# Second-norm tiles of a transformer layer transposed by DMA and squared in the feed-forward part, second-modulation sums moved, TensorE waits put inside matmuls

## The diff under test

- `xn2_transposes` and `take_xn2T` remain for tiles 4 to 7 of the feed-forward part (and 0 to 3 before it). From tile 8 on a DMA transposes the normalised tile out of the single buffer `xn2` straight into `xn2T` (`transpose_xn2`); at the last hidden step of a block VectorE modulates the next block's 8 x 512 columns in place (`modulate`).
- The squares of tiles 4 to 31 are taken in the feed-forward part from the reloaded tiles `xin`, two tiles at a time at hidden steps 1 and 10, each pair with its own Ln and Exp (`second_norm`). The load of the next `xres` and the loads of `xrs` wait for squares no longer.
- The column sums of the second modulation are spread over four key transposes' banks; those of the gate are taken at hidden step 6 of the first block, from a sum kept in `g2_bc`.
- Some waits of TensorE are carried by the first matmul or transpose after them (`pe.on`, `pe.free`) instead of standing as instructions ahead of its weight load.

```diff
 
+
+class Weights(Once):
+
+
+    def __init__(self, engine):
+        super().__init__(engine)
+        self.held = {}
+
+    def on(self, instruction, sem, value):
+
+        if value > max(self.reached.get(id(sem), 0), self.held.get(id(sem), 0)):
+            self.held[id(sem)] = value
+            instruction.wait_op(sem, value, "sem-ge")
+        return instruction
+
+    def free(self, instruction, before):
+
+        return instruction if before is None else self.on(instruction, before[0], before[1])
+
+
 class Pace:
...
+    def take(self, what, sem, value):
+
         b = self.turn[what]
-        if self.left[b] is not None:
-            engine.wait_ge(self.left[b][0], self.left[b][1])
-        self.left[b] = (sem, value)
-        return self.tensors[b]
+        before, self.left[b] = self.left[b], (sem, value)
+        return self.tensors[b], before
 
     def settle(self, engine, which):
...
@@ -498,7 +514,7 @@
             def load_xres(m):
                 sp.wait_ge(d_xs, 16 * m)
                 sp.wait_ge(s_castq[5], 1)
-                sp.wait_ge(s_x2sq, m)
+                sp.wait_ge(s_x2sq, min(m, 4))
                 e.dma_start(out=xres[:], in_=x_d[m * 128:(m + 1) * 128, :]).then_inc(d_xres, 16)
 
...
@@ -560,8 +576,9 @@
                 if it == 2:
 
                     sp.wait_ge(s_castq[7], 1)
+                    sp.wait_ge(s_vone, 3)
                     e.dma_start(out=g1_bc[:], in_=bmod_d[:, 2 * D:3 * D].partition_broadcast(128)).then_inc(d_g1, 16)
-                    e.dma_start(out=g2_bc[:], in_=bmod_d[:, 5 * D:6 * D].partition_broadcast(128)).then_inc(d_g2, 16)
+                    e.dma_start(out=g2_bc[0:1, :], in_=bmod_d[:, 5 * D:6 * D]).then_inc(d_g2, 16)
                 if 8 <= it < 18:
                     load_slab(it + 10)
...
@@ -580,17 +597,25 @@
                 sp.wait_ge(s_y, 2 * t + 2)
                 e.dma_start(out=out_d[t * 128:(t + 1) * 128, :], in_=xrs[t % 2][:]).then_inc(d_out[t % 2], 16)
 
+            def transpose_xn2(t):
+                nxt, tt = divmod(t, 4)
+                sp.wait_ge(s_pu, (nxt - 1) * NJ)
+                sp.wait_ge(s_xn2, t + 1)
+                e.dma_start_transpose(out=xn2T[nxt % 2][:, :, tt * 128:(tt + 1) * 128], in_=xn2[:]).then_inc(d_xn2T, 16)
+
             for blk in range(NB):
                 for tt in range(4):
                     t = 4 * blk + tt
                     if t >= 2:
                         sp.wait_ge(d_out[t % 2], 16 * (t // 2))
                     sp.wait_ge(d_xs, 16 * NT)
-                    sp.wait_ge(s_x2sq, NT)
                     e.dma_start(out=xrs[t % 2][:], in_=xs_d[t * 128:(t + 1) * 128, :]).then_inc(d_xrs[t % 2], 16)
                     if tt == 1 and blk + 1 < NB:
-                        load_xin(4 * blk + 6)
-                        load_xin(4 * blk + 7)
+                        for i in range(4):
+                            if blk >= 1:
+                                transpose_xn2(4 * blk + 4 + i)
+                            if i < 2:
+                                load_xin(4 * blk + 6 + i)
                     if tt == 2 and blk + 2 < NB:
                         load_xin(4 * blk + 8)
...
@@ -606,6 +631,7 @@
             e.dma_start(out=maskA[:], in_=maskA_d).then_inc(d_maskA, 16)
             e.memset(ones[:], 1.0).then_inc(s_vone, 1)
             e.memset(vcaug[:], 1.0).then_inc(s_vone, 1)
+            e.memset(g2_bc[:], 0.0).then_inc(s_vone, 1)
 
             def load_bias(i):
...
-                    mm = e.matmul(bank[:, 2 * b:2 * b + 2], stage[2][:, b * 128:(b + 1) * 128], ones[:, 0:2], start=True, stop=True)
+                for b in range(4 * q, 4 * q + 4):
+                    mm = e.matmul(bank[:, 384 + 2 * b:386 + 2 * b], stage[2][:, b * 128:(b + 1) * 128], ones[:, 0:2], start=True, stop=True)
                 mm.then_inc(s_col, 1)
 
-            def late_gate(h):
-
-                bank = banks.take(pe, ("gate", h), s_eM, h + 1)
+            def late_gate():
+
                 pe.wait_ge(s_acc, 24)
-                e.matmul(bank[:], ones[:], stage[2][:, h * 512:(h + 1) * 512], start=True, stop=True).then_inc(s_col, 1)
+                pe.wait_ge(s_oB, NT)
+                for h in range(2):
+                    e.matmul(pd[h], ones[:], g2_bc[:, h * 512:(h + 1) * 512], start=True, stop=True).then_inc(s_col, 1)
 
             def xn_transposes(p, h):
 
-                bank = bf(banks.take(pe, ("xnT", p, h), (s_eT0, s_eT1)[h], p + 1))
+                bank, before = banks.take(("xnT", p, h), (s_eT0, s_eT1)[h], p + 1)
                 pe.wait_ge(s_xn, 2 * p + 2)
                 pe.wait_ge(s_idb, 1)
                 for k in range(4):
                     for i in range(2):
-                        tr = e.transpose(bank[:, k * 256 + i * 128:k * 256 + (i + 1) * 128],
+                        tr = e.transpose(bf(bank)[:, k * 256 + i * 128:k * 256 + (i + 1) * 128],
                                          xn_bf[:, i, (4 * h + k) * 128:(4 * h + k + 1) * 128], idb[:])
+                        if k == 0 and i == 0:
+                            pe.free(tr, before)
                 tr.then_inc(s_T, 1)
 
             def chunk(x, c):
                 width = 256 if c == 1 else 512
                 c0 = (1280, 0, 1792, 256, 768)[c]
-                bank = banks.take(pe, ("chunk", x, c), s_eC, c_count(x, c))
+                bank, before = banks.take(("chunk", x, c), s_eC, c_count(x, c))
...
                 pe.wait_ge(s_eT0, x // 2 + 1)
                 pe.wait_ge(s_eT1, x // 2 + 1)
                 for k in range(8):
                     pe.wait_ge((s_castq if c in (0, 2) else s_castk)[k], 1)
                     mm = e.matmul(bank[:, 0:width], xnT[(x // 2) % 2][:, k, (x % 2) * 128:(x % 2 + 1) * 128],
                                   w_in[:, k, c0:c0 + width], start=(k == 0), stop=(k == 7))
+                    if k == 0:
+                        pe.free(mm, before)
                     if k == 3 and c != 1:
                         yield
                 mm.then_inc(s_C, 1)
                 yield
 
...
 
             def out_projection(m, h):
-                bank = banks.take(pe, ("out", m, h), s_x, 2 * m + h + 1)
+                bank, before = banks.take(("out", m, h), s_x, 2 * m + h + 1)
                 pe.wait_ge(s_emT, m + 1)
                 pe.wait_ge(s_fold, 8)
                 for k in range(8):
                     mm = e.matmul(bank[:], mT[:, k, :], w_out[:, k, h * 512:(h + 1) * 512], start=(k == 0), stop=(k == 7))
+                    if k == 0:
+                        pe.free(mm, before)
...
             def between(it):
                 x, xq, m = it, it - 1, it - LAG - 1
-                if it == 16:
-                    late_columns()
-                    yield
                 if 2 <= x < NX:
                     yield from chunk(x, 0)
                     yield from chunk(x, 1)
@@ -831,11 +870,6 @@
                     if 0 <= xq < NX:
                         key_transposes(xq)
                     yield
-                if it == 21:
-                    late_gate(0)
-                    yield
-                    late_gate(1)
-                    yield
                 if it % 2 and it < NX - 1:
                     xn_transposes((it + 1) // 2, 0)
...
@@ -860,22 +893,22 @@
                     for g in range(2):
                         rows = slice(64 * g, 64 * g + 64)
                         mm = e.matmul(dst[:, g * 512:(g + 1) * 512].rearrange("p (j i) -> p j i", j=4), k[rows], q[rows, 0:4, :], start=True, stop=True)
+                        if g == 0:
+                            pe.on(mm, s_P, G - 1)
                 else:
                     k = kTb[:, t % RK] if src == "tile" else kcTb[:, :, t * 128:(t + 1) * 128]
                     for pr in range(4):
                         for g in range(2):
                             rows = slice(64 * g, 64 * g + 64)
                             mm = e.matmul(dst[:, g * 512 + pr * 128:g * 512 + (pr + 1) * 128], k[rows, pr, :], q[rows, 4 + pr, :], start=True, stop=True)
+                            if pr == 0 and g == 0:
+                                pe.on(mm, s_P, G - 1)
                 mm.then_inc(s_S, 1)
 
             def values(G):
                 n, i, kind, src, t, extra = FLAT[G]
                 first = i == 0 if kind == "A" else i == NA[n]
                 last = i == (NA[n] - 1 if kind == "A" else len(SLOTS[n]) - 1)
-                if first and kind == "A":
-                    pe.wait_ge(s_oB, n)
-                elif first:
-                    pe.wait_ge(s_oA, n + 1)
                 if extra is None:
                     pe.wait_ge(s_P, G + 1)
                 else:
@@ -888,6 +921,10 @@
                     at = h if kind == "A" else HEADS_B.index(h)
                     mm = e.matmul(po[:, c0:c0 + 65], P[:, G % RP, at * 128:(at + 1) * 128], v[:, hv, 0:65],
                                   start=(first and h % 4 == 0), stop=last, skip_group_check=True)
```

(170 more changed lines are left out.)

11 lines of the change are left out of this document (removed).

## What the kernel has to compute

```python
# per batch element: x (4096, 1024), 8 + 8 heads of 64, FFN_HIDDEN = 2816
mod = (jax.nn.silu(c) @ w_mod[l] + b_mod[l])[:, None, :]
sh1, sc1, g1, sh2, sc2, g2 = jnp.split(mod, N_MOD, axis=-1)
h = _modulate(_rms_norm(x, norm1_g[l]), sh1, sc1)
...
x_new = x + g1 * _merge(o_a, o_b, on_a[l], on_b[l], w_out[l])
h2 = _modulate(_rms_norm(x_new, norm2_g[l]), sh2, sc2)      # h * (1 + scale) + shift
x_new = x_new + g2 * _swiglu(h2, w_gate[l], w_up[l], w_down[l])
...
def _swiglu(h, w_gate, w_up, w_down):
    return (jax.nn.silu(h @ w_gate) * (h @ w_up)) @ w_down
```

## Where the time went without the edit

| | before |
|---|---|
| time, median of 3 | 1841.78 us (1840.75 to 1842.15) |
| the profiled execution: time, span of its slowest core | 1843.31 us, 1841.8 us |
| spans of the 8 cores | 1830.8 to 1841.8 us |
| busy: PE, DVE, ACT | 1682.5 us (91%), 925.0 us (50%), 783.0 us (43%) |
| stretch 400 to 600 us (attention), busy | PE 174.94, DVE 156.59, ACT 162.51 us of 200 |
| stretch 910 to 935 us (first block), busy | PE 19.03, ACT 2.16 us of 25; DMA share 1.04 |
| stretch 1100 to 1400 us (feed-forward), busy | PE 298.47, DVE 95.31, ACT 31.64 us of 300; granted clock 1.00 |
| chain that ended last | PE 61%, ACT 16%, issue 9%, DVE 8%, DMA 6% |

### One profiled run, no edit

One profiled execution on the slowest core, in us unless ns is written; L12 is line 12 of the kernel. 1 busy time (PEld: TensorE's weight loads), 2 busy tenths in 40 slices (PEclk: granted clock), 3 DMA queues, 4 the chain that ended last, 5 costly groups with the idle time before them and its releaser, 6 DMA issues.

```text
span 1841.8 us, 31973 instructions; the slowest of 8 cores (1830.8 to 1841.8 us)
## 1 busy us (share of the span) xinstructions
PE 1682.5 (91%) x12313; PEld 844.2 (46%) x12538; DVE 925.0 (50%) x1673; ACT 783.0 (43%) x1352; POOL 54.8 (3%) x69
## 2 busy tenths in 40 slices
PE   5887888888888888887889999999999999999999
PEld 2444444454444544444444444444444444444444
DVE  1377788878867777775333332333323333233212
ACT  2467788878878888887420110101101011011010
POOL 0110000000000000010100000000000000000000
PEclk9898999999999999997999999999999999999999
DMA  9873233332235122149581202012021120210101
GB/s 276 284 186 105 84 118 119 118 115 88 73 88 108 66 73 73 50 106 191 116 173 53 85 1 105 33 46 91 2 102 36 46 84 10 92 46 23 69 0 69
DMA packets 60883, 165.83 MB, mean 90 GB/s; under 512 B 5440, under 2 KB 22464, under 8 KB 60736
## 3 DMA queue, kind: packets, MB, share of 16 engines
q1 hardware_dynamic: 43904, 144.04, 23.4%
q0 software_dynamic: 16832, 19.73, 7.7%
HBM read 149.92 MB, written 33.55 MB: 100 GB/s over the span
## 4 chain that ended last, share of the span: by engine, by line
PE 61%; ACT 16%; issue 9%; DVE 8%; DMA 6%; SPq 1%; ACTq 0%; DVEq 0%
PE p_po L964 16%; PE p_pss L946 16%; PE p_pss L941 16%; ACT t_P L1170 8%; PE p_fb L777 3%; PE p_fb L742 3%; DMA t_stage<-w_mod 1%; PE p_po L889 1%; DVE t_ms L1232 1%; PE p_pss L868 1%; ACT t_junk L977 1%; ACT t_sq L1025 1%; ACT t_junk L1053 1%; PE p_pss L698 1%; DVE t_P L1269 1%
## 5 line engine op out<-in xcount | busy, mean ns | idle before, releaser
L1184 ACT ACTIVATE t_sg<-p_pss 128x512 f32<-128x512 f32 x176 | 105.1, 597 | 783.4 <-PE p_pss L941 766.3
L1170 ACT ACTIVATE t_P<-p_pss 128x1024 bf16<-128x1024 f32 x378 | 378.7, 1017 | 115.9 <-PE p_pss L862 61.8
L946 PE MATMUL p_pss<-t_xn2T,t_wu 128*128 128x512 bf16 x1380 | 331.5, 380 | 7.3 <-DVE t_actT L1519 5.7
L941 PE MATMUL p_pss<-t_xn2T,t_wg 128*128 128x512 bf16 x1374 | 330.2, 380 | 1.8
L1519 DVE TENSOR_TENSOR t_actT<-p_pss,t_sg 128x512 bf16<-128x512 f32 x176 | 121.7, 691 | 411.0 <-PE p_pss L946 404.5
L964 PE MATMUL p_po<-t_wd,t_actT 128*128 128x512 bf16 x1381 | 303.8, 379 | 1.4
L742 PE MATMUL p_fb<-t_w_in_bf,t_xnT 128*128 128x512 bf16 (+1 forms) x1084 | 247.1, 360 | 13.1 <-issue 7.4
L946 PEld LDWEIGHTS p_pss<-t_xn2T,t_wu 128*128 128x128 bf16 x1408 | 138.0, 98 | 173.0 <-issue 7.8
L964 PEld LDWEIGHTS p_po<-t_wd,t_actT 128*128 128x128 bf16 x1408 | 137.7, 98 | 166.1
L941 PEld LDWEIGHTS p_pss<-t_xn2T,t_wg 128*128 128x128 bf16 x1408 | 136.7, 98 | 159.6 <-issue 1.0
L1529 DVE TENSOR_TENSOR t_tmp<-p_po,t_g_bc 128x512 f32<-128x512 f32 x64 | 44.3, 691 | 219.0 <-PE p_po L964 219.0
(11 more groups left out here) (153 smaller groups left out, 1471.3 us busy)
## 6 DMA issues: line engine op xcount, KB each, us to landing
t_stage<-w_mod SPq DMA_DIRECT2D x24, 1024.0 KB, 9.4
t_xt<-x SPq DMA_DIRECT2D x32, 512.0 KB, 5.3
t_xres<-x SPq DMA_DIRECT2D x32, 512.0 KB, 4.2
xs_scratch<-t_xres SPq DMA_DIRECT2D x32, 512.0 KB, 2.6
t_xin<-xs_scratch SPq DMA_DIRECT2D x32, 512.0 KB, 4.5
t_xrs<-xs_scratch SPq DMA_DIRECT2D x32, 512.0 KB, 3.8
out<-t_xrs SPq DMA_DIRECT2D x32, 512.0 KB, 2.6
t_wf<-w_in SPq DMA_DIRECT2D x8, 640.0 KB, 17.4
```

The lines of the kernel that those rows point to most:

```text
L941: mm = e.matmul(pg[J % 2], wg[g][:, k, jj * 128:(jj + 1) * 128], xn2T[blk % 2][:, k, :], start=(k == 0), stop=(k == 7))
L946: mm = e.matmul(pu[J % 2], wu[g][:, k, jj * 128:(jj + 1) * 128], xn2T[blk % 2][:, k, :], start=(k == 0), stop=(k == 7))
L1170: act.on(e.activation(P[:, G % RP, :], pss[G % 2][:], AF.Exp), s_S, G + 1).then_inc(s_P, 1)
L1184: act.on(e.activation(sg[:], pg[J % 2], AF.Silu), s_pg, J + 1).then_inc(s_sg, 1)
```

## Measured

Faster: a run takes 1.4% less time than it did.

The changed kernel takes 1816.32 us, median of 4 runs (1815.78 to 1816.34), against 1841.26 us (1840.08 to 1842.15) for the kernel before on the same chip: a ratio of 0.9864, 95% interval 0.9847 to 0.9881, or 25 us less.

What follows compares the result with a forecast made beforehand. TensorE was taken to bound both halves, close to saturated in feed-forward and in attention waiting in turn for ScalarE and VectorE. Sum: 1841.8 - 10.6 (transposes) - 11 (squares) - 3 (waits) + 8 (first block) = 1825 us, range 1806 to 1850.

Steps and rivals of the forecast that it cites:

- Transposes off TensorE: Feed-forward part: 24 of 28 tiles leave TensorE, each saving 0.44 us of a hidden step, 10.6 us, all on the path.
- ScalarE's squares: 28 squares of 1.05 us leave ScalarE's attention work for the feed-forward part; about 11 of 29 us counted as gain.
- Waits inside matmuls: TensorE's waits placed inside matmuls let weight loads run ahead; an estimated gain of 3 us.
- Given back in the first block: First feed-forward block: ScalarE waits for reloaded tiles at steps 1 and 10; 8 us counted as lost.
- the mechanism at step 1: First block: ScalarE waits at step 1 for two reloaded tiles, then works 5.5 us before the next SiLU.
- The second wait that was counted: First block: ScalarE waits again at step 10 for a tile asked for at step 7; within the 8 us lost.
- Steady blocks absorb 5.5 us of ScalarE work: Feed-forward part: each pair's Ln, Exp and two table loads cost ScalarE about 5.5 us; overlapping steps should let TensorE absorb it.
- The strongest other side: Four serial DMA transposes a block, 20 us each, end 14 us late, six times: about 1910 us; slower given 0.17.

## Looking back

### Why the prediction was right in direction, and in size partly by luck, and where its sum was wrong

The prediction was 1825 us, 1806 to 1850, faster. The time is 1816.3 us: inside, 9 us below. The gain is 25 us where 17 were forecast. The main cause of the measured gain is two parts of nearly equal size: the partition sums of the second modulation taken out of the attention iterations, 10.2 us (with only them left of the change, first to 31st store took 693.8 instead of 704.0 us), and the 24 tiles transposed by DMA, 10.7 us (with them back on TensorE the feed-forward blocks took 846.2 instead of 835.5 us). The squares add 5 us or a little more in attention and lose 13 in the first block. With only the sums and the later hidden step of the reloaded tiles left of the change, the whole kernel took 1826.6 us, ratio 0.9914 (0.9899 to 0.9930), some 16 us less: 10.2 in attention and 4.5 in the first block. That the forecast came near is partly luck: it had no term for the sums, and counted about 5 us too much for squares and waits.

- **Transposes off TensorE, 10.6 us.** Right: 10.7 us. It was read as the difference of two hidden steps, 3.90 and 3.46 us, and the blocks it was applied to have no idle time on TensorE, so the whole difference was on the path. The trace of the kernel with the transposes back shows 0.45 us each, 24 times.
- **The moved sums, left out of the sum.** This is the step that failed. The prediction names these matmuls nowhere and so puts their move at nothing, without a reason. Their cost was not their busy time but the place: 16 small fp32 products at the head of an iteration held TensorE for 3.71 us while exponentials and VectorE stood behind, and the gate's two products waited 1.41 and 2.46 us for PSUM banks that others had yet to empty. The two iterations took 28.6 and 31.4 us where their neighbours took 22.7 and 24.4. In groups of four behind key transposes the columns lengthened three intervals by 0.7 to 0.9 us. This was to be seen in the trace before: the store of every tile is a mark, and in the trace of the slowest core two intervals of thirty stood out by 6 and 7 us.
- **ScalarE's squares, 11 of 29 us.** Over-sized: with the squares put back, first to 31st store took 690.0 instead of 684.6 us, 5.4 us. That is 0.18 us an iteration on average, for a square of 1.05 us. The loads' waits for the squares went with them and are not told apart.
- **Waits inside matmuls, 3 us.** An estimate with no measured value behind it, and not told apart from nothing: with the waits put back ahead of the weight loads the attention stretch took 684.6 us, as in the changed kernel, and the whole 1821.4 us, ratio 0.9881 (0.9866 to 0.9897) against 0.9864 (0.9847 to 0.9881). The attention stretch fell from 693.8 to 684.6 us when waits and squares were both changed, more than the 5.4 us of the squares alone; the remaining 3.8 us show only between kernels that still have the squares (693.8 against 690.0 us), so the two seem to overlap, and no single share is right for both orders.
- **Given back in the first block, 8 us.** The net was 8.5 us, and the mechanism at step 1 was right: ScalarE waited 17.8 us for a tile in its in-order queue and all SiLUs stood behind it. With the squares of tiles 4 to 7 taken out of that block it fell from 98.1 to 85.4 us and the kernel to 1804.7 us. But that the size fits is luck: without ScalarE's wait the block takes about 85 us and not the 89.6 of before, by the traces mostly since VectorE turns to the late tile one hidden step later (TensorE's wait behind it was 3.4 to 6.3 us before and is 3.2 at most with only the sums and this step changed), so ScalarE's wait costs 13. The second wait that was counted, at step 10 for a tile asked for at step 7, did not come: the squares at step 10 of the first block started without one on seven cores, and after 0.5 us on the eighth.
- **Steady blocks absorb 5.5 us of ScalarE work.** Right: the steps around the squares and two table loads of the second block stay at 3.46 us.
- **The strongest other side, DMA transposes of 20 us.** Did not come: they land 2.7 us after issue (median of 24), and VectorE waits for none. The Trainium skill ("Advanced Engine Details and Errata", X-Bar Transpose (TRN2)) says that transpose DMAs are as fast as regular ones. The trace neither bears this out nor contradicts it: it has 2.7 us for 256 KB beside 3.9 to 5.6 us for the loads and 2.8 to 3.5 us for the stores of 512 KB, and no plain copy of the same tile.

By parts: start -2.6, attention -19.4, first block +8.5, the rest -10.7, together -24.2 us. The prediction had 14, 8 and 10.6 for the last three; of the 9 us that it missed, 8 are the sums (10.2) and the start (2.6), less the 4.8 that it gave too much for squares and waits (14 against 19.4 - 10.2). The 2.6 us at the start stay open: the first store varies by 6 us from core to core (184.4 to 190.1 us), and no run isolates them. The smaller load of the gate's bias does not bring them: with only the sums moved, and this load with them, the first store came at 191.7 us, against 191.3 before.

### What to carry to other kernels

Before costing a change, list the intervals between marks that repeat, such as the stores of tiles: an interval that stands out points at work that the groups of busy times don't show as costly, and moving that work can be worth more than its busy time (here 10.2 us for 6.1 us of products, though they are all still done). Work moved to an idle engine is free only if its input has landed: here one late load stopped all that ScalarE had queued behind it; give such work a step at which the load is sure, as leaving out one block of eight did here for 12 us. Where TensorE had no idle time, what left it counted in full (24 times 0.45 us).

### What the runs showed of the hardware that was not expected

- Products with only two columns are not cheap in fp32: 16 of them made 32 TensorE records and held the engine for 3.71 us, 232 ns each, as long as a bf16 product of 512 columns (eight in 1.73 us). Their weight loads of 128x128 fp32 are 190 to 192 ns in the records, against 98 ns in bf16.
- A DMA transpose of 128x1024 bf16 inside SBUF landed in 2.7 us (median of 24), beside loads and stores of other tiles, and didn't delay TensorE in the blocks after the first. It is made of small packets: the kernel has 30769 DMA packets under 512 bytes with the 24 transposes and 5425 with them back on TensorE.
- A stall of 14.3 us costs TensorE more than itself: the granted clock was still 0.50 three us after it, and the eight matmuls after it took 3.39 us until the next eight could start, instead of 1.73 us. After a stall of 1.73 us it stayed at 1.00.
